# The order of the six matmuls of a block in the in-, out- and down projection of a hybrid decoder step

## The chip, the cores and the metric

The kernel is one launch on one core of a Trainium2 chip. The metric is its device time in microseconds (us); lower is better. TensorE does the matrix products, VectorE (DVE) and ScalarE (ACT) work on SBUF and PSUM, GpSimd (POOL) on SBUF, and the DMA queues move data between HBM and SBUF.

## What is computed

One step of a one-layer hybrid decoder in float32, for a prompt of 512 tokens with 16 learned meta tokens ahead of it, and for 8 sample sequences with one new token each (536 tokens in all, width 2048):

```python
hn = rms_norm(h, norm1_g)
z  = hn @ w_in                                  # (2048, 4608): conv gates B and C, conv value, q, k, v
yc = rms_norm(B * conv3(C * xc), conv_norm_g)   # gated short convolution, 1024 wide
ya = rms_norm(attention(rope(q), rope(k), v, sinks), attn_norm_g)   # window of 128, 16 heads, 4 kv heads
h  = h + concat(yc, ya) @ w_out                 # (2048, 2048)
f  = silu(rms_norm(h) @ w_gate) * (rms_norm(h) @ w_up)              # (2048, 5632) each
h  = h + f @ w_down                             # (5632, 2048)
y  = rms_norm(h, final_norm_g)
```

The new keys, values and convolution inputs are outputs too.

## The kernel before

Every large product is done in three passes of the float32r type. An operand is split into a high part (`w_hi`, `a_hi`, `f_hi`: rounded to float32r) and a low part (`w_lo`, `a_lo`, `f_lo`: what rounding left over), and the result is the sum of high times high, high weight times low activation, and low weight times high activation. The weights are the stationary operand, a 128x128 block each; the activations are the moving operand, token by token along the free dimension, feature-major.

The stages follow each other on TensorE in program order:

1. **V projection, first part** (`v_part`, L616): the v columns of `w_in` while the input is still being transposed. Three passes per block, in an order of its own.
2. **In-projection** (`unit`, L583): a unit is one 128-column block of `w_in` against all 16 blocks of the contraction (`k`), for all tokens. The tokens are two halves `h` of `n` columns, each with a PSUM bank of its own (`pu[slot][:, h, 0:n]`), since one bank doesn't hold them all. `n` is 268 (`W_KV`), 262 (`W_CX`) or 260 (`W_OUT`). So a unit is 16 times 2 halves times 3 passes, 96 matmuls. Attention's own small matmuls are put between blocks of a unit as `inserts` (scores L686, transposes L695, values L706).
3. **Out-projection** (`project`, through the same `unit` with `split=True`): 16 units, n = 260, the first eight `k` into `pu`, the last eight into `pa`.
4. **Gate and up projection** (`product`, L855): a scheme of seven products for eight, each product a chain of eight blocks times three passes of 260 columns into a single PSUM bank: 24 matmuls. Its passes stand in `PASSES`: high weight with high X, low weight with high X, high weight with low X. This part is not touched.
5. **Down projection** (`down_tile`, L931): 11 chunks of 512 rows of `w_down`, each with 16 tiles; a tile is 4 blocks times 2 halves times 3 passes, 24 matmuls of 260 columns, into the two banks of `pair[q]`. VectorE adds each tile to `res_d` (`add`, L1838), which frees the banks.

What orders the work around these lines: TensorE waits once per unit for its two banks (`free[slot]`) and for the halves of the split weights (`lo_made`), with `ready` also once per block for `a_lo_made`; a down tile waits for `dfree[o]` and, in a chunk's first tile, once per block for `f_lo_made`. All of these waits stand before the first of a block's six matmuls. ScalarE makes `w_hi` from the raw weights (L1010 in the touched stages), VectorE `w_lo` (L1374). The last matmul of a unit or tile tells `unit_done` or `down_done`, on which the readers of PSUM and the makers of the next weights wait.

Of the kernel before, what the change touches and what calls it, by code (L numbers as in the profile page):

```python
# [29 lines left out]
P = 128  # L30
# [22 lines left out]
FT = 4  # L53
# [3 lines left out]
W_KV, W_CX, W_OUT = TOK // 2, (TOK - 12) // 2, OUT // 2  # L57
# [203 lines left out]
def build(nc, t):  # L261

    ctx = ExitStack()
    with ctx:
        def sb(c, name, shape, dt=F32):
            return c.enter_context(nc.sbuf_tensor(name, shape, dt))


        w_hi = sb(ctx, "w_hi", [P, 2, UNIT], F32R)
        w_lo = sb(ctx, "w_lo", [P, 2, UNIT], F32R)  # L270
# [8 lines left out]
        with ExitStack() as c1:  # L279
# [24 lines left out]
            a_hi = sb(c1, "a_hi", [P, KT, TOK], F32R)  # L304
            a_lo = sb(c1, "a_lo", [P, KT, TOK], F32R)
# [97 lines left out]
        pair = [pu[0][:, :, :], pu[1][:, :, :], pa[:, 0:2, :], pa[:, 2:4, :]]  # L403
# [153 lines left out]
        def _(pe):  # L557
            mm = nc.tensor.matmul

            def unit(m, slot, col0, n, inserts=None, ready=None, order=None, tell=False, split=False):  # L560

                order = order or range(KT)
                for pos, k in enumerate(order):
                    if inserts and pos in inserts:
                        inserts[pos]()
                    if pos == 0:
                        pe.wait_ge(s.lo_made, 4 * m + 2 * slot + 1)
                    if pos == 8 or (pos < 8 and k >= 8 and order[pos - 1] < 8):
                        pe.wait_ge(s.lo_made, 4 * m + 2 * slot + 2)
                    if ready:  # L570
                        pe.wait_ge(s.a_lo_made, ready + pos)
                    if split:
                        outs = pu[slot] if k < 8 else pa[:, 2 * slot:2 * slot + 2, :]
                        start, stop = k in (0, 8), k in (7, 15)
                        outs = [outs[:, h, 0:n] for h in range(2)]
                    else:
                        outs = [pu[slot][:, h, 0:n] for h in range(2)]
                        start, stop = pos == 0, pos == KT - 1
                    w = slice(k * P, k * P + P)
                    passes = [(w_hi, a_hi), (w_hi, a_lo), (w_lo, a_hi)]  # L580
                    for i, (wt, a) in enumerate(passes):
                        for h in range(2):
                            last = mm(outs[h], wt[:, slot, w], a[:, k, col0 + h * n:col0 + h * n + n],  # L583
                                      start=start and i == 0, stop=stop and i == 2)
                    if tell and pos < KT - 1:
                        last.then_inc(s.act_free, 1)
                last.then_inc(s.unit_done, 1)
# [22 lines left out]
            def v_part(k, slot, i):  # L610
                wt, a = [(w_hi, a_hi), (w_lo, a_hi), (w_hi, a_lo)][i]
                if (i, k) in ((1, 0), (0, 8)):

                    pe.wait_ge(s.lo_made, k // 4 + slot + 1)
                for h in range(2):
                    last = mm(pu[slot][:, h, 0:W_KV], wt[:, slot, k * P:k * P + P],  # L616
                              a[:, k, h * W_KV:h * W_KV + W_KV], start=k == 0 and i == 0, stop=k == KT - 1 and i == 2)
                return last
# [25 lines left out]
            for slot in range(2):  # L644
                for k in range(KT - 3, KT):
                    pe.wait_ge(s.a_lo_made, k + 1)
                    for i in range(3):
                        last = v_part(k, slot, i)
# [22 lines left out]

            pe.wait_ge(s.free0, 1)
            unit(1, 0, 0, W_KV, {4: norm1_sum, 12: turn_v})
            pe.wait_ge(s.free1, 1)
            unit(1, 1, 0, W_KV)

            def scores(g, i):
# [94 lines left out]
            def mixers(g, last_g=False):  # L772

                for n in range(8):
                    m, slot = 4 * g + (U_P1 + n) // 2, n % 2
                    pe.wait_ge(free[slot], m)
                    if n >= 5:
                        pe.wait_ge(s.o_copied, 4 * g + n - 4)
                    if last_g and n == 3:
                        pe.wait_ge(s.knat_copied, 2)  # L780
                    if last_g and n == 7:
                        pe.wait_ge(s.sexp, 1)
                    if 3 <= n <= 6:
                        scores(g, n - 3)
                    ins = {}
                    if n >= 4:
                        ins[4] = lambda n=n: turn_p(g, n - 4)
                        ins[12] = lambda n=n, m=m, slot=slot: values(g, n - 4, m, slot)
                    if last_g:
                        if n == 1:  # L790
                            ins[8] = knat
                        if n in (2, 3):
                            ins[8] = lambda n=n: kcache(n - 2)
                        if n == 6:
                            ins[2] = lambda m=m, slot=slot: sample_scores(m, slot)
                        if n == 7:
                            ins[2] = sample_turn
                            ins[8] = sample_values
                            ins[15] = turn_u
                    unit(m, slot, CX0 if n in (2, 3, 5, 6) else N_META, W_CX if n in (2, 3, 5, 6) else W_OUT,  # L800
                         ins, tell=last_g and n == 7)
# [120 lines left out]
            def down_tile(c, par_c, d, o, q):  # L922

                slot = d % 2
                f_hi, f_lo = f_hl[par_c]
                for k in range(FT):
                    if d == 0 and o == 0:
                        pe.wait_ge(s.f_lo_made, 4 * c + k + 1)
                    for i, (wt, a) in enumerate([(w_hi, f_hi), (w_hi, f_lo), (w_lo, f_hi)]):
                        for h in range(2):  # L930
                            last = mm(pair[q][:, h, 0:W_OUT], wt[:, slot, 512 * k + P * o:512 * k + P * o + P],  # L931
                                      a[:, k, h * W_OUT:h * W_OUT + W_OUT],
                                      start=k == 0 and i == 0, stop=k == FT - 1 and i == 2)
                last.then_inc(s.unit_done if o == 3 else s.down_done, 1)

            def down(c, par_c):
                for d in range(4):
                    pe.wait_ge(s.lo_made, 2 * (4 * c + U_P3 + d) + 2)
                    for o in range(4):
                        if not (isinstance(c, int) and c == 0 and d == 0):  # L940
                            pe.wait_ge(dfree[o], 4 * c + d)
                        down_tile(c, par_c, d, o, o)
# [4 lines left out]
            for d in range(1):  # L947
                pe.wait_ge(s.lo_made, 2 * U_P3 + 2)
                for o in range(4):
                    if o == 1:  # L950
                        pe.wait_ge(s.f_made, 4 * NPAIR)
                    down_tile(0, 0, d, o, o)
            for d in range(1, 4):
                pe.wait_ge(s.lo_made, 2 * (U_P3 + d) + 2)
                for o in range(4):
                    pe.wait_ge(dfree[o], d)
                    down_tile(0, 0, d, o, o)
# [17 lines left out]
            for x in range(KT):  # L975
                d, o = x // 4, x % 4
# [8 lines left out]
            for i, (sq, done, n_sq) in enumerate([(acc_d, s.acc_added, 55), (u_d, s.last_squared, 1)]):  # L985
                pe.wait_ge(done, n_sq)
                for b in range(5):
                    n = P if b < 4 else NB
                    last = mm(pu[0][0:n, 0, b:b + 1], sq[:, P * b:P * b + n], ones[:, 0:1],
                              start=i == 0 and b == 0, stop=True, skip_group_check=True)  # L990
# [1110 lines left out]
```

## Time and profile before

| what | value |
|---|---|
| median of 3 runs | 2154.18 us (2153.99 to 2154.61) |
| the profiled execution, its own time | 2152.49 us |
| its span | 2150.9 us |
| TensorE matmul busy | 2100.2 us, 98% |
| TensorE weight load busy (beside the matmuls) | 2071.8 us, 96% |
| VectorE busy | 1295.8 us, 60% |
| ScalarE busy | 745.0 us, 35% |
| GpSimd busy | 310.3 us, 14% |
| mean granted TensorE clock | 0.991 of full speed |

Matmuls overlap in the profile (one is shown for some 283 ns while the next starts 119 ns after it), so their durations don't add up; the distance from one start to the next does. A piece of the chain of waits ("x48") is such a run of matmuls with its length. PE is the matmul, PEld the load of the stationary operand that belongs to each.

### The profile page before, as it was taken

To read this page: it belongs to the slowest core of one execution; us is meant where nothing else is said; L and a number is where in the kernel's file an instruction comes from. 1 tells how busy PE (TensorE), PEld (TensorE's weight loads), DVE (VectorE), ACT (ScalarE), POOL (GpSimd) and SP (SyncE) were. 2 spreads that over 40 slices of the span, in tenths; PEclk is the share of its full clock that TensorE was granted. 3 is DMA by queue.
4 is the path that set the end of the run, shared out by engine and by line. 5 is a ranking of instruction groups with operands and counts; after the bars stand their busy time and mean duration, and the time that the engine had idled before them with its cause. 6 is when DMAs were issued, how large, how long until landed. Compare 5 with 4: busy or idle time off the path is not lost.

```text
span 2150.9 us, 42343 instructions
## 1 busy us (share of the span) xinstructions
PE 2100.2 (98%) x17349; PEld 2071.8 (96%) x17349; DVE 1295.8 (60%) x1535; ACT 745.0 (35%) x1053; POOL 310.3 (14%) x282
## 2 busy tenths in 40 slices
PE   7999999999999699999999999999999999999997
PEld 6999999999999699999999999999999999999997
DVE  6644444456544687777777777777765444544455
ACT  4333323234122344444444444444442222222121
POOL 5121212423766200000000000000000000000014
PEclk9999999999999899999999999999999999999998
DMA  8422222332444243333333333333345333333322
GB/s 258 140 80 78 78 83 73 105 95 71 148 131 134 68 130 117 127 112 113 127 118 111 123 123 111 118 127 112 113 155 200 119 105 112 130 118 104 117 79 80
DMA packets 249750, 249.54 MB, mean 116 GB/s; under 512 B 7054, under 2 KB 206326, under 8 KB 249480
## 3 DMA queue, kind: packets, MB, share of 16 engines
q1 hardware_dynamic: 241200, 229.30, 33.2%
q0 software_dynamic: 3328, 12.47, 1.7%
q10 hardware_dynamic: 5160, 6.88, 0.9%
q8 instruction: 47, 0.77, 0.1%
q14 instruction: 15, 0.12, 0.0%
HBM read 223.78 MB, written 26.93 MB: 117 GB/s over the span
## 4 chain that ended last, share of the span: by engine, by line
PE 96%; DVE 2%; ACT 0%; POOL 0%; DMA 0%; issue 0%; ACTq 0%; DVEq 0%; POOLq 0%
PE pu L855 32%; PE pu L583 23%; PE pu L931 13%; PE pa L931 11%; PE pa L855 9%; PE pa L583 4%; PE pa L686 1%; PE pu L706 1%; PE pu L616 1%; PE pa L695 1%; DVE a_lo L1488 0%; PE pa L972 0%; DVE w_lo L1381 0%; DMA cvs<-conv_w 0%; DVE a_hi L1390 0%; DVE a_lo L1393 0%
## 5 line engine op out<-in xcount | busy, mean ns | idle before, releaser
L855 PE MATMUL pu<-X,w_hi 128*128 128x260 f32 x3824 | 698.3, 283 | 8.1 <-DVE X L1704 8.1
L855 PEld LDWEIGHTS pu<-X,w_hi 128*128 128x128 f32 x3824 | 595.8, 189 | 8.8 <-issue 8.8
L855 PE MATMUL pu<-X,w_lo 128*128 128x260 f32 x1912 | 541.3, 283 | 0.0
L1010 ACT ACTIVATE w_hi<-w_raw 128x1024 fp32r<-128x1024 f32 x184 | 184.8, 1052 | 649.2 <-PE pa L931 360.6
L855 PEld LDWEIGHTS pu<-X,w_lo 128*128 128x128 f32 x1912 | 361.4, 189 | 0.0
L1374 DVE TENSOR_TENSOR w_lo<-w_raw,w_hi 128x1024 fp32r<-128x1024 f32 x184 | 239.8, 1344 | 108.2 <-ACT w_hi L1010 108.2
L583 PE MATMUL pu<-a_hi,w_hi 128*128 128x260 f32 (+2 forms) x1344 | 277.0, 287 | 0.7 <-ACT cvs L1055 0.5
L583 PE MATMUL pu<-a_lo,w_hi 128*128 128x260 f32 (+2 forms) x1344 | 272.3, 284 | 0.0
L583 PE MATMUL pu<-a_hi,w_lo 128*128 128x260 f32 (+2 forms) x1344 | 271.7, 284 | 0.0
L583 PEld LDWEIGHTS pu<-a_hi,w_hi 128*128 128x128 f32 x1344 | 207.8, 189 | 13.0 <-issue 11.7
L855 PE MATMUL pa<-X,w_hi 128*128 128x260 f32 x1136 | 213.9, 282 | 0.0
L583 PEld LDWEIGHTS pu<-a_hi,w_lo 128*128 128x128 f32 x1344 | 208.9, 190 | 0.0
L583 PEld LDWEIGHTS pu<-a_lo,w_hi 128*128 128x128 f32 x1344 | 207.9, 189 | 0.0
L855 PEld LDWEIGHTS pa<-X,w_hi 128*128 128x128 f32 x1136 | 179.4, 188 | 0.0
L1655 DVE TENSOR_TENSOR w_lo<-w_raw,w_hi 128x1024 fp32r<-128x1024 f32 x105 | 126.6, 1222 | 70.7 <-ACT w_hi L1218 68.2
L1655 DVE TENSOR_TENSOR w_lo<-raw_b,w_hi 128x1024 fp32r<-128x1024 f32 x105 | 126.6, 1222 | 70.3 <-ACT w_hi L1218 69.0
L855 PE MATMUL pa<-X,w_lo 128*128 128x260 f32 x568 | 160.4, 282 | 0.0
L931 PE MATMUL pu<-f_hi,w_hi 128*128 128x260 f32 x768 | 155.4, 284 | 3.2 <-DVE w_lo L1816 3.2
L1838 DVE TENSOR_TENSOR res_d<-pa,res_d 128x520 f32<-128x520 f32 x80 | 55.9, 699 | 166.6 <-PE pa L931 166.6
L931 PE MATMUL pu<-f_hi,w_lo 128*128 128x260 f32 x768 | 154.6, 283 | 0.0
L931 PE MATMUL pu<-f_lo,w_hi 128*128 128x260 f32 x768 | 153.5, 281 | 0.0
L1655 DVE TENSOR_TENSOR w_lo<-S,w_hi 128x1024 fp32r<-128x1024 f32 x84 | 102.9, 1225 | 63.0 <-ACT w_hi L1218 63.0
(253 smaller groups left out, 3261.6 us busy)
## 6 DMA issues: line engine op xcount, KB each, us to landing
w_raw<-w_gate SPq DMA_DIRECT2D x44, 1024.0 KB, 5.1
w_raw<-w_down SPq DMA_DIRECT2D x88, 512.0 KB, 4.1
raw_b<-w_up SPq DMA_DIRECT2D x42, 1024.0 KB, 5.1
w_raw<-w_in SPq DMA_DIRECT2D x72, 512.0 KB, 4.9
w_raw<-w_out SPq DMA_DIRECT2D x32, 512.0 KB, 4.0
fraw<-f_t SPq DMA_DIRECT2D x11, 1040.0 KB, 7.4
f_t<-fbuf SPq DMA_DIRECT2D x42, 260.0 KB, 2.1
q_s<-x_t POOLq DMA_DIRECT2D x16, 260.0 KB, 3.4
```

The source lines that it names most:

```text
L583: last = mm(outs[h], wt[:, slot, w], a[:, k, col0 + h * n:col0 + h * n + n], start=start and i == 0, stop=stop and i == 2)
L616: last = mm(pu[slot][:, h, 0:W_KV], wt[:, slot, k * P:k * P + P], a[:, k, h * W_KV:h * W_KV + W_KV], start=k == 0 and i == 0, stop=k == KT ...
L686: last = mm(s_ps[:, 2 * pr + hh, :], q_s[r, hh, P * i:P * i + P], k_g[r, P * i:P * i + 256], start=hh == 0, stop=True, skip_group_check=True)
L695: last = pe.transpose(flat[:, 1024 + 512 * a + P * h:1024 + 512 * a + P * h + P], prob[:, h, P * a:P * a + P], ident[:, :])
L706: last = mm(o[HEAD * pr:HEAD * pr + HEAD, :], v_g[:, i + a, :], p_t[:, a, 256 * pr:256 * pr + 256], start=a == 0, stop=a == 1)
L855: last = mm(bank, w_slot(w, slot)[:, P * j:P * j + P], X[:, 2 * x + lo, HT * j:HT * j + HT], start=start and j == 0 and i == 0, stop=j == ...
L931: last = mm(pair[q][:, h, 0:W_OUT], wt[:, slot, 512 * k + P * o:512 * k + P * o + P], a[:, k, h * W_OUT:h * W_OUT + W_OUT], start=k == 0 a ...
L1010: act.activation(w_hi[:, slot, part], w_raw[:, slot, part], ACT.Copy).then_inc(s.hi_made, 1)
L1374: dve.tensor_tensor(w_lo[:, slot, part], w_raw[:, slot, part], w_hi[:, slot, part].bitcast(F32), ALU.subtract).then_inc(s.lo_made, 1)
L1655: dve.tensor_tensor(tiles8(w_slot(w_lo, slot)), form_src(raw_set[kind], f), tiles8(w_slot(w_hi, slot)).bitcast(F32), ALU.subtract).then_in ...
L1838: dve.tensor_tensor(r, pair[q][:, :, 0:W_OUT], r, ALU.add).then_inc(dfree[q], 1)
```

## The change

Only the order of the six matmuls of a block changes, in `unit` and in `down_tile`. `v_part` and `product` stay.

```diff
+            SNAKE = [(w_hi, 0, 0, True, False), (w_lo, 0, 0, False, False), (w_lo, 0, 1, True, False),
+                     (w_hi, 0, 1, False, False), (w_hi, 1, 0, False, True), (w_hi, 1, 1, False, True)]
+
             def unit(m, slot, col0, n, inserts=None, ready=None, order=None, tell=False, split=False):
...
-                    passes = [(w_hi, a_hi), (w_hi, a_lo), (w_lo, a_hi)]
-                    for i, (wt, a) in enumerate(passes):
-                        for h in range(2):
-                            last = mm(outs[h], wt[:, slot, w], a[:, k, col0 + h * n:col0 + h * n + n],
-                                      start=start and i == 0, stop=stop and i == 2)
+                    for wt, a, h, opens, closes in SNAKE:
+                        last = mm(outs[h], wt[:, slot, w], (a_hi, a_lo)[a][:, k, col0 + h * n:col0 + h * n + n],
+                                  start=start and opens, stop=stop and closes)
...
-                    for i, (wt, a) in enumerate([(w_hi, f_hi), (w_hi, f_lo), (w_lo, f_hi)]):
-                        for h in range(2):
-                            last = mm(pair[q][:, h, 0:W_OUT], wt[:, slot, 512 * k + P * o:512 * k + P * o + P],
-                                      a[:, k, h * W_OUT:h * W_OUT + W_OUT],
-                                      start=k == 0 and i == 0, stop=k == FT - 1 and i == 2)
+                    for wt, a, h, opens, closes in SNAKE:
+                        last = mm(pair[q][:, h, 0:W_OUT], wt[:, slot, 512 * k + P * o:512 * k + P * o + P],
+                                  (f_hi, f_lo)[a][:, k, h * W_OUT:h * W_OUT + W_OUT],
+                                  start=k == 0 and opens, stop=k == FT - 1 and closes)
```

The six matmuls, written weight part, activation part, half:

| | 1 | 2 | 3 | 4 | 5 | 6 |
|---|---|---|---|---|---|---|
| before | hi hi h0 | hi hi h1 | hi lo h0 | hi lo h1 | lo hi h0 | lo hi h1 |
| after | hi hi h0 | lo hi h0 | lo hi h1 | hi hi h1 | hi lo h0 | hi lo h1 |

## Rows read from the trace of the kernel before

**Rows 1.** Page, parts 1 and 4: busy time by engine; shares of the last chain.

```profile
PE 2100.2 (98%) x17349; PEld 2071.8 (96%) x17349; DVE 1295.8 (60%) x1535; ACT 745.0 (35%) x1053; POOL 310.3 (14%) x282
PE pu L855 32%; PE pu L583 23%; PE pu L931 13%; PE pa L931 11%; PE pa L855 9%; PE pa L583 4%; PE pa L686 1%; PE pu L706 1%; PE pu L616 1%; PE pa L695 1%; DVE a_lo L1488 0%; PE pa L972 0%; DVE w_lo L1381 0%; DMA cvs<-conv_w 0%; DVE a_hi L1390 0%; DVE a_lo L1393 0%
```

**Rows 2.** Groups of TensorE instructions, shapes kept apart: busy, mean ns, idle before.

```profile
L583 PE MATMUL pu<-a_hi,w_hi 128*128 128x260 f32 x768 | 156.7, 285 | 0.2 <-DVE a_lo L1488 0.2
L583 PE MATMUL pu<-a_hi,w_hi 128*128 128x262 f32 x512 | 106.8, 290 | 0.0
L583 PE MATMUL pa<-a_hi,w_hi 128*128 128x260 f32 x256 | 51.5, 282 | 1.9 <-DVE a_lo L1488 1.8
L583 PE MATMUL pu<-a_hi,w_hi 128*128 128x268 f32 x64 | 13.5, 293 | 0.5 <-ACT cvs L1055 0.5
L931 PE MATMUL pu<-f_hi,w_hi 128*128 128x260 f32 x768 | 155.4, 284 | 3.2 <-DVE w_lo L1816 3.2
L931 PE MATMUL pa<-f_hi,w_hi 128*128 128x260 f32 x640 | 128.4, 282 | 0.0
```

**Rows 3.** Page, part 5: a group of matmuls and the weight loads belonging to it.

```profile
L583 PE MATMUL pu<-a_hi,w_hi 128*128 128x260 f32 (+2 forms) x1344 | 277.0, 287 | 0.7 <-ACT cvs L1055 0.5
L583 PEld LDWEIGHTS pu<-a_hi,w_hi 128*128 128x128 f32 x1344 | 207.8, 189 | 13.0 <-issue 11.7
```

**Rows 4.** Chain of waits in order of time: start us, length us, what.

```profile
431.27 5.86 PE pu L583 x48
...
540.80 5.71 PE pa L583 x48
...
700.77 5.73 PE pa L583 x48
...
750.94 22.93 PE pa L855 x192
...
811.14 25.80 PE pu L855 x216
...
1573.67 25.80 PE pu L855 x216
...
1625.89 5.73 PE pa L931 x48
...
1855.22 5.73 PE pa L931 x48
```

**Rows 5.** Timeline of TensorE in the gate and up projection: start, length, instructions.

```profile
1301.77 0.40 PE L855 MATMUL pu<-X,w_hi 128*128 128x260 f32 x2
1302.01 0.28 PE L855 MATMUL pu<-X,w_lo 128*128 128x260 f32 x1
1302.13 0.40 PE L855 MATMUL pu<-X,w_hi 128*128 128x260 f32 x2
...
1307.74 0.28 PE L855 MATMUL pu<-X,w_lo 128*128 128x260 f32 x1
1307.86 0.40 PE L855 MATMUL pu<-X,w_hi 128*128 128x260 f32 x2
```

**Rows 6.** The same view of the down projection.

```profile
1799.88 0.40 PE L931 MATMUL pa<-f_hi,w_hi 128*128 128x260 f32 x2
1800.11 0.40 PE L931 MATMUL pa<-f_lo,w_hi 128*128 128x260 f32 x2
1800.35 0.40 PE L931 MATMUL pa<-f_hi,w_lo 128*128 128x260 f32 x2
...
1802.74 0.40 PE L931 MATMUL pa<-f_hi,w_hi 128*128 128x260 f32 x2
```

**Rows 7.** Windows: stretch, its us; busy by engine; granted clock; DMA share; GB/s.

```profile
130.00:530.00 400.00, 398.00 (x3240) 378.24 (x3239) 188.69 (x300) 137.32 (x268) 108.02 (x112) 1.00 0.28 81
1615.00:2100.00 485.00, 481.75 (x4034) 481.40 (x4034) 244.94 (x307) 105.52 (x124) 12.01 (x10) 1.00 0.35 119
```

**Rows 8.** Who waited for whom: us in total, times, longest.

```profile
ACT w_hi L1010 <- PE pa L931: 360.6, 40, 13.0
DVE res_d L1838 <- PE pa L931: 166.6, 80, 2.2
ACT w_hi L1010 <- PE pu L583: 148.5, 31, 9.9
```

## The prediction

> **What bounds the kernel now.** I read the page's busy times first, then the chain that ended last. TensorE is busy 98% of the span, and the matmuls of three lines hold 92% of the chain: L855 41%, L583 27%, L931 24% [rows 1]. The change touches L583 and L931. Then I took the windows of two stages with touched lines. The granted clock is 1.00 in both, the upper of its two levels (2.4 GHz), while VectorE is busy for half of either stretch and the DMA engines for a third [rows 7]. The engines that feed and drain TensorE wait for it: ScalarE's `w_hi` 360.6 us for the down tiles and 148.5 us for the units, VectorE's adds 166.6 us [rows 8]. So in these stages the time is a number of matmuls times the distance between two starts, and what an order of matmuls can change is that distance alone.
>
> **How many matmuls are touched.** The grouped view shows the first of the three passes of each form; its two sister passes have the same count. L583: 768 + 512 + 256 + 64 = 1600, times 3 = 4800. L931: 768 + 640 = 1408, times 3 = 4224 [rows 2]. Together 9024. About 0.2% of the time, 4.3 us, is what a measurement of this kernel can tell from no change; that is 0.48 ns for each of the 9024.
>
> **What one costs now.** The chain gives long stretches without a gap. Down projection: from 1625.89 to 1855.22 lie 40 pieces of 48, 229.33 us / 1920 = 119.44 ns. Out-projection: from 540.80 to 700.77 lie 28 pieces of 48, 159.97 us / 1344 = 119.03 ns. Gate and up, not touched: 25.80 / 216 = 119.44 ns, first and last piece alike, and 22.93 / 192 = 119.43 ns. Units of 262 columns: 5.86 / 48 = 122.1 ns [rows 4]. If one column passed in each cycle of the granted 2.4 GHz, 260 columns would take 108.3 ns (my estimate of a floor; no row here shows it reached). That leaves at most 11.1 ns of each distance to something else, and the question is whether the order has a part in it.
>
> **The change part by part.** It removes and adds no instruction: six matmuls, each with its own weight load, stay six. What changes is what two neighbours share. I name the steps from one matmul to the next W (same weights, other columns), M (same moving columns, other weights) and B (both differ), the step into the next block included. Before, a block is W W W B W B: 4 W, 2 B. After, it is M W M W W B: 3 W, 2 M, 1 B. So a block's time changes by 2M - W - B, and there are 9024 / 6 = 1504 blocks.
>
> The trace of before has no M in the touched lines, but the gate and up products are made of it: their passes share X in the step from `w_hi` to `w_lo`, and the two other steps change both. There a block is M B B. This is the nearest row for the price, of the same engine, column count and types, and I take it. Three readings:
>
> (a) Averages. The down projection with two thirds W and one third B runs at 119.44 ns; the gate and up products, without W, with one third M and two thirds B, at 119.44 ns [rows 4]. If sharing weights saved anything against changing both, the products would be slower. Two equations leave one combination open, M dear or cheap with B and W set against it, so averages alone don't prove M = B.
>
> (b) Single steps. In the timeline an "x2" entry is the step B inside it and then M to the next `w_lo`; from `w_lo` to the next entry is one B. Between the entries of 1301.77 and 1307.86 there are 17 of each. The 17 x2-to-`w_lo` distances sum to 4.06 us (M + B = 238.8 ns), the 17 `w_lo`-to-x2 distances to 2.03 us (B = 119.4 ns); the total, 6.09 us over 51 matmuls, is 119.4 ns each [rows 5]. So M = 119.4 ns too. The starts are rounded to 10 ns, which leaves roughly 0.8 ns of doubt on a mean of 17. In the down projection, entry to entry is W + W, W + B, W + B; the quoted block has 0.23, 0.24 and 0.24 us, and the four blocks to 1802.74 take 2.86 us for 24 matmuls, 119.2 ns [rows 6]. W is not shorter than B by more than the rounding.
>
> (c) Addresses. The out-projection, in the very order of the down projection, runs 0.41 ns faster (119.03 against 119.44), and the 262-column units 2.6 ns slower for two columns more, which by that floor are 0.83 ns [rows 4]. Something in the operands' places moves the distance by tenths of a nanosecond up to 1.8 ns, and a new order could move it too. Bound: 0.41 ns either way on all 9024, 3.7 us; for the 512 x 3 = 1536 matmuls of 262 columns [rows 2] up to 1.8 ns either way, 2.8 us, if the order undid or doubled it.
>
> The sum by (b): 2M - W - B = 0, so 1504 x 0 = 0 us. With 0.8 ns of doubt on M and the average M + 2B fixed, B moves by half of that the other way; 2M - B moves by 2.0 ns in a block, 1504 x 2.0 = 3.0 us either way.
>
> **PSUM.** The halves' banks were alternated in every step; now two of six steps (1 to 2, 3 to 4) stay in a bank. The products of L855 stay in a single bank for 24 matmuls and have the same 119.44 ns [rows 4]: cost nothing. Should that cover fail, this is the rival of the slower side.
>
> **Waits.** All waits stand ahead of a block's first matmul, and none is moved. The second half's bank is opened by the third matmul instead of the second, and both halves are closed by the fifth and sixth as before; `unit_done` and `down_done` ride on the same sixth. No DMA, no queue of SP or POOL and nothing on ScalarE or VectorE moves. Cost nothing; the cover is only that TensorE's own pace doesn't change.
>
> **Sum.** 2152.49 + 0 = 2152.5 us for an execution like the profiled one. The median of the runs shown stands 1.7 us above it, so I put 2154.2 us.
>
> **Rivals.**
>
> *The 11.1 ns come from changing operands (faster).* If a step that changes both were what costs, and shared steps nothing, the 2 B of 6 before would carry 6 x 11.1 = 66.6 ns, 33.3 each; one fewer in a block saves 1504 x 33.3 = 50 us: 2104 us. Against it: the products with 4 B in 6 would then run at 108.3 + 22.2 = 130.5 ns, and they run at 119.44 [rows 4]. A small form survives: M cheaper than W and B by 2 ns, somewhat past the doubt in (b), gives 1504 x 4 = 6 us: 2148.2 us. TensorE's feeders have the slack for it [rows 7, 8]. The Trainium skill, "TensorE: Matmul & The Clock Gate", section "Back-to-back issue gap", gives N/2.4 + 2.5 ns for an isolated warm matmul; an estimate by that page for 260 columns is 110.8 ns. The trace disagrees by 8.6 ns; were an order like this one the way to that pace, the sum would be 9024 x 8.6 = 78 us less. Chance of any of this: 8%.
>
> *The pair on the same columns and the same bank is dear (slower).* Place: the steps 1 to 2 and 3 to 4, where two matmuls read the same words of SBUF and write the same bank of PSUM one after the other. For it: M is not seen in these stages. Against: L855 has exactly this step in every block, at no price I can read [rows 5]. From 1.43 ns a pair it decides (4.3 us / 3008 pairs); at 2.2 ns it gives 6.6 us: 2160.8 us. 6%.
>
> *A repeated weight is not really loaded again (slower).* Then three repeats in six after against four before are a loss. Each load that comes back could cost the 11.1 ns at most: 1504 x 11.1 = 16.7 us, 2170.9 us. Against it: each group of 1344 matmuls has 1344 weight loads, though four in six repeat the block just loaded [rows 3], and W is no shorter than B [rows 6]. The Trainium skill says under "LDWEIGHTS — get the stationary operand into the array" (same page, step 1) that loading apart from computing lets a kernel load once and multiply repeatedly; by that rule this change goes the wrong way. The trace shows that this kernel doesn't use it. 2%.
>
> *The change doesn't do what it says.* Since every matmul brings its own load, sharing an operand removes no work; as far as the count goes there is nothing that the order can save. It gives the same time as the forecast and is held in it.
>
> **Numbers.** Forecast, no measurable change: 84%, at 2154.2 us. Faster rivals 8%, slower ones 8%. For the range I take the address bound of 3.7 us, which covers the 3.0 us of (b), less a little below, where the trace has no row that speaks for a gain: 2150.8 to 2157.8 us. It leaves out the rivals (16%) and a few per cent of the forecast's own tail. Faster by over 0.2% 8%, within it 84%, slower 8%.
>
> **What would show it.** The chain of waits of the changed kernel should have pieces of 48 matmuls of L583 and L931 (their new lines) at 5.7 us, and the untouched products at 25.80 us per 216. The timeline should show the new names, `w_hi` x1, `w_lo` x2, `w_hi` x3, with 0.12, 0.24 and 0.36 us from entry to entry. If the entries that begin with M are off by 1.5 ns or more in the mean, a rival holds. As many weight loads as matmuls should remain, 17349. The prediction is wrong if the pieces of 48 in the down projection leave 5.71 to 5.76 us (0.48 ns each way would be 0.023), or if a wait of TensorE appears that is not in the present list.

## The result and the profile after

The changed kernel takes 2158.62 us (median of 20 runs, 2154.57 to 2160.64) against 2154.11 us before (20 runs, 2152.31 to 2157.14): ratio 1.0019, 95% interval [1.0012, 1.0026]. That is slower by 4.5 us, and outside the range given. Three of the 20 runs had a mean granted clock of 0.991 and took 2154.6 to 2154.8 us; the other 17 had 0.988 to 0.990 and took 2157.5 us or more. The experiments come back to this split.

The page of the changed kernel, span and part 1. The numbers of instructions are those of before [rows 1]; TensorE is busy 5.3 us longer, no other engine's busy time moves by more than 1.5 us:

```profile
span 2156.9 us, 42343 instructions
...
PE 2105.5 (98%) x17349; PEld 2077.2 (96%) x17349; DVE 1295.3 (60%) x1535; ACT 745.7 (35%) x1053; POOL 311.8 (14%) x282
```

Its chain of waits (start us, length us, what), from several stretches:

```profile
118.56 11.89 PE pu L584 x96
...
150.41 5.85 PE pu L584 x48
...
179.21 5.77 PE pu L584 x48
...
224.93 11.89 PE pu L584 x96
...
331.29 11.89 PE pu L584 x96
...
543.62 5.77 PE pa L584 x48
...
705.27 5.79 PE pa L584 x48
...
755.37 22.93 PE pa L856 x192
...
1578.10 25.80 PE pu L856 x216
...
1624.34 7.52 PE pu L931 x48
1631.86 5.73 PE pa L931 x48
```

Against [rows 4], stage by stage:

- **Out-projection**: from 543.62 to 705.27 lie 28 pieces of 48, 161.65 us / 1344 = 120.28 ns for a matmul; before it was 119.03. The pieces grew from 5.71 to 5.77 us.
- **In-projection**: the same piece of 96 comes around in each pass of the loop over head groups. Its starts are 106.37 and 106.36 us apart. In the kernel before they were 105.98 us apart, as the next fence shows. Half of a group's eight units have 260 columns, and the growth is mostly there: 5.71 us for 48 before, 5.77 now (the pieces at 179 us). The 262-column pieces keep their 5.85 us.
- **Down projection**: a piece still takes 5.73 us.
- **Gate and up**: 25.80 us for 216 and 22.93 for 192, as before.

The chain of the kernel before, for the loop over head groups and for the first piece of the down projection:

```profile
118.52 11.92 PE pu L583 x96
...
150.32 5.85 PE pu L583 x48
...
179.09 5.71 PE pu L583 x48
...
224.50 11.92 PE pu L583 x96
...
1619.91 5.97 PE pu L931 x48
```

Two decimals of a piece hide part of this. The traces hold the start of each matmul to about a nanosecond, and the means of these starts over whole blocks give the distance from one matmul to the next:

| matmuls | before, ns | changed, ns |
|---|---|---|
| out-projection, 260 columns | 119.05 | 120.25 |
| in-projection, 260 columns | 119.24 | 120.13 |
| in-projection, 262 columns | 121.75 | 121.95 |
| down projection, 260 columns | 119.48 | 119.47 |

The first piece of the down projection took 5.97 us before and takes 7.52 now. The pieces after it keep 5.73 us, so this is no pace of the order; it goes with the granted clock. The granted clock (the third number from the right, behind the busy times and ahead of the DMA share) in windows of the changed kernel:

```profile
500.00:520.00 20.00, 20.00 (x144) 19.25 (x144) 8.64 (x19) 8.03 (x12) 5.25 (x9) 0.83 0.28 80
...
1610.00:1635.00 25.00, 21.76 (x169) 21.58 (x169) 12.66 (x19) 7.46 (x10) 1.07 (x2) 0.93 1.01 378
```

and in the same windows of the kernel before:

```profile
500.00:520.00 20.00, 20.00 (x158) 19.21 (x157) 9.81 (x23) 9.06 (x15) 7.83 (x12) 0.91 0.27 80
...
1610.00:1635.00 25.00, 21.75 (x182) 21.58 (x182) 13.91 (x19) 6.14 (x6) 0.00 (x0) 1.00 0.83 313
```

At the lower of its two levels (1.2 of 2.4 GHz) TensorE spent about 0.17 x 2 x 20 = 6.8 us of the first window now and 0.09 x 2 x 20 = 3.6 us before; in the second 0.07 x 2 x 25 = 3.5 us now and none before. My estimate is that 3.4 us at half speed cost some 1.7 us where TensorE is busy throughout; the first piece of the down projection grew by 1.55 us. So of the 6.0 us between the two profiled spans, about 3.4 us are a slower pace in the two projections (0.38 us for each of four groups, the fourth taken to be like the others; 1536 x 1.25 ns in the out-projection), and the other 2.6 us go with two more such stretches. The chain agrees when its starts are compared: the changed kernel is 0.4 us late at its second head group (224.93 us), 2.8 us at the out-projection's piece of 543.62, 4.4 us at the gate and up products and still at the down projection's first piece, and 6.0 us behind that piece. The next section separates the two causes.

What TensorE did before the clock fell near 510 us (at 509.0 us here, at 509.2 before): a run of 32 matmuls of 8 columns (the samples' attention values), in the timeline of the changed kernel:

```profile
506.53 4.54 PE L761 MATMUL pa<-xs,kv 128*128 128x8 f32 x32
510.92 0.57 PE L584 MATMUL pu<-a_hi,w_hi 128*128 128x260 f32 x1
```

In the kernel before, the last of them began 0.5 us ahead of the fall. Near 1616 us it is the wait for the down projection's first weights, unchanged at 3.2 us:

```profile
PE pu L931 <- DVE w_lo L1816: 3.2, 1, 3.2
```

### The profile page after: what moved, and what is told of

Read it like the earlier page. It is cut to its first block, busy times and chain, and to the rows that moved or that the text cites. A ratio compares the mean times of both kernels' runs of the same rounds, so it can differ in the third digit from the quotient of the medians.

```text
span 2156.9 us, 42343 instructions
## 1 busy us (share of the span) xinstructions
PE 2105.5 (98%) x17349; PEld 2077.2 (96%) x17349; DVE 1295.3 (60%) x1535; ACT 745.7 (35%) x1053; POOL 311.8 (14%) x282
## 4 chain that ended last, share of the span: by engine, by line
PE 96%; DVE 2%; DMA 0%; ACT 0%; POOL 0%; issue 0%; ACTq 0%; DVEq 0%; POOLq 0%
PE pu L856 32%; PE pu L584 23%; PE pu L931 13%; PE pa L931 11%; PE pa L856 9%; PE pa L584 4%; PE pa L687 1%; PE pu L707 1%; PE pu L617 1%; PE pa L696 1%; DVE a_lo L1488 0%; PE pa L972 0%; DVE w_lo L1381 0%; DMA cvs<-conv_w 0%; DVE a_hi L1390 0%; DVE a_lo L1393 0%
## 5 line engine op out<-in xcount | busy, mean ns | idle before, releaser
L584 PE MATMUL pu<-a_hi,w_hi 128*128 128x260 f32 (+2 forms) x1344 | 387.9, 289 | 0.7 <-ACT cvs L1055 0.5
L1374 DVE TENSOR_TENSOR w_lo<-w_raw,w_hi 128x1024 fp32r<-128x1024 f32 x184 | 239.6, 1344 | 109.4 <-ACT w_hi L1010 109.4
L584 PEld LDWEIGHTS pu<-a_hi,w_hi 128*128 128x128 f32 x1344 | 255.9, 190 | 13.0 <-issue 11.7
L931 PE MATMUL pu<-f_hi,w_hi 128*128 128x260 f32 x768 | 219.1, 285 | 3.2 <-DVE w_lo L1816 3.2
L931 PE MATMUL pa<-f_hi,w_hi 128*128 128x260 f32 x640 | 180.8, 283 | 0.0
L931 PE MATMUL pu<-f_hi,w_lo 128*128 128x260 f32 x768 | 155.0, 283 | 0.0
L931 PE MATMUL pu<-f_lo,w_hi 128*128 128x260 f32 x768 | 154.6, 282 | 0.0
```

What stands on the lines that cost most here:

```text
L584: last = mm(outs[h], wt[:, slot, w], (a_hi, a_lo)[a][:, k, col0 + h * n:col0 + h * n + n], start=start and opens, stop=stop and closes)
L1374: dve.tensor_tensor(w_lo[:, slot, part], w_raw[:, slot, part], w_hi[:, slot, part].bitcast(F32), ALU.subtract).then_inc(s.lo_made, 1)
```

## The experiments

Times of the changed parts are given for one execution of each, the profiled one; ratios are given where several were timed. The kernels r1_banks, r2_columns and r3_one_place ran once each. "Pieces" are those of 48 matmuls in the out-projection, "groups" the distance between the starts of the recurring piece of 96.

### Which stage pays

**p1_in**: the new order only where `split` is false.

```diff
-                    for wt, a, h, opens, closes in SNAKE:          # unit
+                    for wt, a, h, opens, closes in (PLAIN if split else SNAKE):
-                    for wt, a, h, opens, closes in SNAKE:          # down_tile
+                    for wt, a, h, opens, closes in PLAIN:
```

> The new order in the in-projection's units alone; out- and down projection keep the old one. Theory A (place): the distance between two matmuls depends on where the operands of neighbours lie in SBUF; the price sits in 260-column units over a_hi/a_lo and nowhere else. Then each mixer group is 0.37 us longer (106.0 to 106.4), 1.2 us in all, the out-projection keeps 119.06 ns and the down tiles 2866 ns. Theory B (clock): what comes on top is extra stretches at half clock that are hit when the stages are shifted in time; with the groups 1.1 us later the second such stretch near 512 us should appear here, 1.7 us more: 1.0013. Rival C (a pair on the same moving columns is dear everywhere): the same price per pair in 262-column units, 3 to 4 us in all.

**p2_out**: the same with `(SNAKE if split else PLAIN)` in `unit`.

> The new order in the out-projection alone. A: 5.77 us for 48 matmuls instead of 5.71, 1.8 us over the stage, mixer groups at 106.0 us; total +1.8 us, ratio 1.0008. B: no second half-clock stretch near 512 us, since nothing ahead of it moved; one near 1625 us may still appear, as the down projection starts later. C: the same as A here.

**p3_down**: `PLAIN` in `unit`, `SNAKE` in `down_tile`.

> The new order in the down projection alone. A: tiles stay at 2866 ns, ratio 1.000, total within 0.5 us. B: everything ahead is unmoved, so the clock list equals that of the kernel before: no stretch near 1625 us. C: slower by 1.2 ns for each pair, 1408 pairs, 1.7 us.

`PLAIN` is the order before; the remarks behind `#` in the lines above only say where the line stands. Chain of waits of p1_in:

```profile
118.61 11.89 PE pu L587 x96
...
224.98 11.89 PE pu L587 x96
...
563.41 5.71 PE pa L587 x48
```

of p2_out:

```profile
118.53 11.92 PE pu L587 x96
...
224.52 11.92 PE pu L587 x96
...
563.93 5.77 PE pa L587 x48
```

The groups are at 106.37 us with the in-projection's order changed and at 105.99 without; the pieces at 5.77 us with the out-projection's and 5.71 without; in p3_down the down pieces stay at 5.73. So each stage's pace moves with that stage's order alone. Medians: p1_in 2156.19 us, ratio 1.0006 [0.9997, 1.0015]; p2_out 2156.20, 1.0010 [1.0001, 1.0019]; p3_down 2154.42, 1.0001 [0.9992, 1.0010]; the kernel before 2154.01. The three differences of medians, 2.2 + 2.2 + 0.4 = 4.8 us, are near the 4.5 us of the whole, but each is uncertain by some 2 us, and those of p1_in and p3_down can't be told from nothing. The attribution to stages rests on the paces. By them theory A passes for the stages, but for 0.2 ns on each matmul of 262 columns, where it wanted nothing. C, in its form that any pair on the same columns is dear, falls with p3_down: 1408 such pairs, and the down pieces are no longer.

Theory B doesn't pass as it was put. Windows of p1_in:

```profile
500.00:520.00 20.00, 20.00 (x171) 19.21 (x170) 10.42 (x23) 10.59 (x16) 8.07 (x12) 1.00 0.27 80
1610.00:1630.00 20.00, 16.75 (x128) 16.58 (x127) 10.34 (x15) 4.13 (x4) 0.00 (x0) 0.91 1.03 390
```

of p3_down:

```profile
500.00:520.00 20.00, 20.00 (x158) 19.20 (x157) 9.79 (x23) 9.04 (x15) 7.79 (x11) 0.91 0.26 80
1610.00:1630.00 20.00, 16.76 (x127) 16.58 (x127) 10.34 (x15) 4.24 (x5) 0.00 (x0) 0.91 1.04 394
```

p1_in was to have a second stretch at half clock near 510 us and has none at all. p3_down, with nothing ahead of the down projection moved, has the stretch near 1620 us that the profiled kernel before lacked. So it needs no shift ahead of it. Eleven of the 14 profiles have it, r1_banks too, whose passes and columns are those of before; the kernel before, p6_shift and q3_half lack it, though the wait of 3.2 us is in all 14. The 1.55 us of the down projection's first piece are thus no effect that can be put down to the order. Near 510 us the profiles show 3.4 us at the lower clock in p2_out, p3_down and every later kernel whose groups take about 106.0 us, but none or two such stretches (6.8 us) where the groups take 106.3 to 106.5, save in r3_one_place, which has one. For the changed kernel none or two fits its runs: 17 at the lower mean clock some 4 us above the three at 0.991. How late the samples' matmuls come doesn't settle it: p1_in and the changed kernel are the same up to the out-projection and begin these matmuls at 506.58 and 506.53 us, and have none and two; p6_shift, with the old order, begins them at 506.62 us and has one. I have single profiles for this and no run that moves the samples' matmuls alone, so the part of the clock is read, not shown.

### Is it where the operands lie against the weights?

**p6_shift**: the kernel before with a gap; **p7_shift_snake**: the changed kernel with the same gap.

```diff
+            sb(c1, "pad_a", [P, 16])
             a_hi = sb(c1, "a_hi", [P, KT, TOK], F32R)
```

> The kernel before, old order, with 64 bytes of unused SBUF ahead of a_hi and a_lo, so that both lie 64 bytes further on against the weights. A: if the operands' relative places set the distance, the pace of the out-projection leaves 119.06 ns, either way by up to about 1 ns, with no change in order. If only the order counts (C) it stays at 5.71 us for 48.

> The changed kernel with 64 bytes of unused SBUF ahead of a_hi and a_lo. A by absolute or relative place: the out-projection's 5.77 us for 48 moves. C: 5.77 stays.

Chain of waits of p6_shift:

```profile
564.98 5.71 PE pa L584 x48
```

of p7_shift_snake:

```profile
226.43 11.89 PE pu L585 x96
...
332.77 11.89 PE pu L585 x96
...
562.43 5.77 PE pu L585 x48
```

Neither the pieces nor the groups move: 5.71 us (and groups of 105.98) with the old order, 5.77 and 106.34 with the new. Ratios 1.0000 [0.9991, 1.0009] and 1.0014 [1.0004, 1.0024]. Theory A as I had put it, activations against weights, fails for these at 64 bytes. It isn't nothing everywhere: in the means of the starts the 262-column matmuls went from 121.75 ns to 121.93 by the gap alone, where before, p2_out, p3_down, q4_last and r1_banks agree on 121.75. A wider gap or another row pitch was not tried.

### Is it what neighbours share?

Three other orders, in all three projections (`ORDER6` in the place of `SNAKE`):

```diff
+ q2_least: hi hi h0, lo hi h1, hi lo h0, hi hi h1, lo hi h0, hi lo h1
+ q3_half:  hi hi h0, lo hi h0, hi lo h0, hi hi h1, lo hi h1, hi lo h1
+ q4_last:  hi hi h0, hi hi h1, lo hi h0, lo hi h1, hi lo h0, hi lo h1
```

> Six matmuls in an order that shares least, in all three projections: hi hi h0, lo hi h1, hi lo h0, hi hi h1, lo hi h0, hi lo h1: one step with the same weights, five that change both, none on the same columns, banks always alternated. C (a pair on the same columns is dear): no such pair, so 5.71 us for 48 in the out-projection. A (places of both neighbours): some other value between 5.69 and 5.80, down tiles at 2866 ns. If a shared operand saved anything, this would be the slowest order of all, over 5.77.

> One half after the other: hi hi, lo hi, hi lo for h0, then the same for h1: two pairs on the same columns as in the changed kernel, one step with the same weights, three that change both, and three matmuls in a row in one bank. C, or the bank as its cause: 5.77 us for 48 in the out-projection or more, since the bank is kept in four of six steps. A: not bound to 5.77.

> The halves side by side as before, but the low weights' pass second and the low activations' last, as the changed kernel ends its block: no pair on the same columns, banks alternated. C: 5.71 us for 48 in the out-projection. A, or the step out of a_lo into the next block as the cause: above 5.71, up to 5.77. Down tiles 2866 ns in either case.

Chain of waits of q2_least:

```profile
224.75 11.89 PE pu L587 x96
...
330.73 11.89 PE pu L587 x96
...
563.81 5.71 PE pa L587 x48
...
1700.67 5.73 PE pu L934 x48
```

of q3_half:

```profile
225.48 11.90 PE pu L587 x96
...
331.76 11.90 PE pu L587 x96
...
561.31 5.76 PE pu L587 x48
```

q4_last has 5.71 us and 105.99 like the kernel before. Ratios: q2_least 0.9997 [0.9987, 1.0007], q3_half 1.0013 [1.0003, 1.0022], q4_last 1.0001 [0.9992, 1.0011].

q2_least is the telling one. Five of its six steps change both operands, one shares weights, and it runs at the very pace of the old order, which shares weights in four. By the starts of the matmuls it is 119.04 ns against 119.05 in the out-projection. So sharing the weights with a neighbour is worth nothing there in either direction. (In the 262-column units q2_least takes 121.95 ns against 121.75, the same as the changed kernel.) The orders with pieces of 5.71 us have the sequence of the halves in common, 0 1 0 1 0 1. Those with 5.75 us or more have 0 0 1 1 0 1 and 0 0 0 1 1 1.

### Columns or banks?

The half of a matmul sets both the columns that it reads and the PSUM bank that it writes. Two kernels take these apart; both keep the old order of passes, and put some products into the wrong half's sum or take them from the wrong half's columns. A third reads half 0 throughout and leaves half 1's products out. The same edit stands in `down_tile`; the lines below show `unit`.

```diff
-                    for wt, a, h, opens, closes in SNAKE:
-                        last = mm(outs[h], wt[:, slot, w], ...
+                    for wt, a, h, bank, opens, closes in ORDER6:
+                        last = mm(outs[bank], wt[:, slot, w], ...
+ r1_banks:     columns 0 1 0 1 0 1, banks 0 0 1 1 0 1
+ r2_columns:   columns 0 0 1 1 0 1, banks 0 1 0 1 0 1
+ r3_one_place: columns 0 0 0 0 0 0, banks 0 1 0 1 0 1
```

> Passes and columns in the old order (halves 0 1 0 1 0 1), only the PSUM banks written in the changed kernel's order (0 0 1 1 0 1); some products so land in the other half's sum. Theory A2 (the order of the two halves as places in SBUF sets the pace): 5.71 us for 48 in the out-projection. Theory P (staying in a PSUM bank costs): 5.77.

> The mirror: passes in the old order, banks alternated, only the moving columns taken in the changed kernel's order of halves (0 0 1 1 0 1); some products are of the other half's columns. A2: 5.77 us for 48 in the out-projection, and mixer groups of 106.37 us. P: 5.71 and 105.99.

> Old passes and banks, but the moving columns are those of half 0 in all six matmuls, so half 1's products are not computed. A2: the pace of the out-projection moves again, to a value of its own; if it is the change of half that costs, below 119 ns, if staying on a half does, above 120.3. P: 5.71.

Chain of waits of r1_banks:

```profile
224.77 11.92 PE pu L587 x96
...
330.76 11.92 PE pu L587 x96
...
563.92 5.71 PE pa L587 x48
```

of r2_columns:

```profile
225.03 11.91 PE pu L587 x96
...
331.37 11.91 PE pu L587 x96
...
563.73 5.77 PE pa L587 x48
...
1702.96 5.73 PE pu L934 x48
```

of r3_one_place:

```profile
561.64 5.77 PE pu L587 x48
...
1701.17 5.76 PE pa L934 x48
```

The banks' order of the changed kernel with the old columns gives the old pace, 5.71 us and 105.99. The columns' order with the old banks and old passes gives the changed kernel's, 5.77 and 106.34. The loss of pace in these two stages is thus in the order in which the moving columns are read. r3_one_place missed its expectation in both forms: 5.77, neither below 5.71 nor above the changed kernel. In the out-projection, never leaving a half costs the same as the changed kernel's order, and here the down pieces grow too, to 5.76.

### Another order with shared neighbours

**r4_turn**: hi hi h0, hi hi h1, lo hi h1, lo hi h0, hi lo h0, hi lo h1.

> Another order in which neighbours share an operand, halves 0 1 1 0 0 1: hi hi h0, hi hi h1, lo hi h1, lo hi h0, hi lo h0, hi lo h1 (three steps with the same weights, one on the same columns, two that change both). C (each pair on the same columns costs some 3.6 ns): half of the changed kernel's loss, 5.74 us for 48. A2: a value set by the sequence of the halves, above 5.71 since the half is kept in two of six steps; down tiles 2866 ns.

Chain of waits of r4_turn:

```profile
225.00 11.95 PE pu L587 x96
...
331.45 11.95 PE pu L587 x96
...
563.89 5.77 PE pa L587 x48
...
1703.28 5.76 PE pu L934 x48
```

The out-projection gives 5.77 with one pair on the same columns, where C wanted 5.74, and the down pieces, expected unmoved, grow by 0.03 us to 5.76. The means of the starts give 119.99 ns instead of 119.48 there, 2.2 us over 4224 matmuls. Ratio 1.0023 [1.0013, 1.0032], the slowest of the complete kernels. No order tried beats the kernel before.

What is left of C is that a pair on the same columns is dear in the units alone. Every slow order has such a pair, r2_columns too, and every order with 5.71 us has none; an order that stays on a half without reading the same columns twice in a row was not run. Against it stand the sizes in the out-projection: one pair 120.14 ns (r4_turn), two pairs 120.25 (the changed kernel) but 119.87 (q3_half), three pairs 120.27 (r3_one_place). How often a half is kept doesn't order them either: two, two, four and six steps of six, in the same sequence. Also against it are the single steps of the out-projection, from the start of each matmul of the block to the next, in ns (W, M and B as in the prediction):

| from matmul | 1 | 2 | 3 | 4 | 5 | 6 |
|---|---|---|---|---|---|---|
| before | 119.0 W | 118.2 W | 120.0 W | 119.8 B | 119.0 W | 118.3 B |
| changed | 120.7 M | 119.9 W | 119.7 M | 120.3 W | 119.9 W | 121.0 B |

The two steps M take 120.2 ns in the mean and the other four 120.3. The loss isn't seen at the pairs; it is spread over the block. A delay that a matmul passes on to the start of a later one can't be excluded by this, so C in this narrow form is unlikely, not refuted.

## Why the prediction was wrong

- **The count and the bound** (TensorE's pace alone; L583 and L931; 9024 matmuls, no instruction more or less) held: the same 17349 matmuls and weight loads, and no new wait of TensorE.
- **Down projection, 0 us**: right, 5.73 us before and after.
- **PSUM at no cost**: right, and shown by r1_banks.
- **W = B**: right for the out-projection, and shown by q2_least. The rival of a weight that isn't loaded again falls with it: one repeat instead of four costs nothing. The Trainium skill ("TensorE: Matmul & The Clock Gate", step 1, "LDWEIGHTS — get the stationary operand into the array") says that loading apart from computing lets a kernel load once and multiply repeatedly. These kernels load for every matmul (17349 of each), so no run here tests that; repeating the weights in neighbours, with a load each, saved nothing.
- **The step that failed is (b), the price of M from the gate and up products, with (c) as its bound.** The sum 2M - W - B = 0 supposed that a step's price goes by what two neighbours share and carries over from one order and one stage to another. It does neither. In the out-projection a block of six took 7.2 to 7.5 ns more (by the starts, and by 6 x 1.25), in the down projection nothing, for the same steps. The step M itself was not what cost: in the changed out-projection it takes 120.2 ns, and the steps W and B beside it 120.3, in the mean 1.2 ns over the order before. What counts is the sequence of places in the moving tile, and the products of L855, with columns and pitch of their own, say nothing on that for `a_hi` and `a_lo`.
- **(c) looked in the right direction, with too small a size.** It read 0.41 ns from two stages in the same order; a new order in one stage moved 1.25 ns. I spread 0.41 ns over 9024 matmuls (3.7 us). Measured: 1.25 ns on the 1536 of the out-projection, 1.9 us by the pace, and 0.38 us for each of four groups, 1.5 us. This term is 3.4 us where the sum had 0, and alone it would have led to 2157.6 us, still within the range. That the bound would have held it is luck: a third of the size on six times the matmuls of the out-projection. The 122.1 ns of (c) came from one piece of 5.86 us; the mean of the starts is 121.75, so its 1.8 ns for the 262-column units was 1.5.
- **A cost that the prediction left out**: the granted clock. I read 1.00 for two long stretches and stopped there; the stretch near 510 us, where the samples' 32 small matmuls stand, lies in the first of the two and vanishes in its average, but has 0.91 in a window of 20 us. That the time at the lower clock could differ there was no term, and about 1 us of the 4.5 remains for it (4.5 - 3.4). The interval of the ratio makes the 4.5 anything from 2.6 to 5.6 us, so this remainder is not shown. The median's last 0.8 us beyond the range's upper end lie in it.
- **Rivals**: the slower one of 6% had the right sign, but its cause, two matmuls in a row on the same words and bank, doesn't hold as it was put: the bank is refuted by r1_banks, the pair as a general price by p3_down. The faster one is refuted by q2_least too: changing both operands at five steps of six adds nothing; and the steps M of the changed kernel are no shorter than the others.
- **The signs it named** for being wrong looked at the steps M, the down projection and the list of waits. None of them came, though the forecast failed: the loss sat in the pieces of the units, for which it gave 5.7 us without a bound.

## What to carry to other kernels

When every matmul brings its own weight load and starts follow at a steady distance, don't reorder to share an operand between neighbours: shared weights were worth nothing here, and no order with shared columns was faster. But an order does set which columns follow which, and that moved the pace by 1% in one stage and not at all in another with a different pitch. Such a price must be measured in the stage itself, from the length of a piece of 48 matmuls, where 0.02 us can be read. And look at the granted clock in short windows before a difference of 2 or 3 us is put down to a change: here profiles of kernels that are the same up to that place differ by two stretches of 3.4 us at the lower clock.

## What was not expected of the hardware

- The distance between two matmuls of 260 columns depends on the sequence of moving columns: 119.0 ns with halves 0 1 0 1 0 1 over `a_hi` and `a_lo`, 120.3 with 0 0 1 1 0 1 or with one half throughout; over `f_hi` and `f_lo` 119.5 for either of the first two, and 120.0 for one half throughout or for 0 1 1 0 0 1. Why is open: moving both activation tiles by 64 bytes against the weights changed nothing for these.
- With this change the 262-column matmuls, which read the same tiles, grew by 0.2 ns alone (121.75 to 121.95). In these units q2_least costs the same 0.2 ns with the halves alternated, and a gap of 64 bytes 0.18 ns with the old order, so the sequence of halves isn't the whole account there.
- The granted clock fell in a stretch where TensorE never stopped, at 509 us, 0.5 us after the start of the last of 32 matmuls of 8 columns in the kernel before and among them in the changed one (0.91 and 0.83 over the 20 us around it). In three profiles (p1_in, r2_columns, r4_turn), with the same matmuls 1 us later, it didn't fall there at all.
